# The projection to u of a hybrid encoder layer: three blocks of split products become unsplit fp32 products

**Trace summary.** One profiled execution on the slowest core, in us unless ns is written; L12 is line 12 of the kernel. 1 busy time (PEld: TensorE's weight loads), 2 busy tenths in 40 slices (PEclk: granted clock), 3 DMA queues, 4 the chain that ended last, 5 costly groups with the idle time before them and its releaser, 6 DMA issues.

```text
span 551.2 us, 7965 instructions; the slowest of 8 cores (538.7 to 551.2 us)
## 1 busy us (share of the span) xinstructions
PE 507.0 (92%) x3080; PEld 420.5 (76%) x3080; DVE 267.1 (48%) x658; ACT 265.0 (48%) x496; POOL 166.1 (30%) x82
## 2 busy tenths in 40 slices
PE   6997889998959989699899997799999999999995
PEld 4446667876747768588699743799999999988884
DVE  4089957929995999999912002421212212100004
ACT  3475464787543136497536312643434434353332
POOL 1300000000000000000000001558788887899880
PEclk8998998999888998799999899799999999999998
DMA  7677746814827460320040153335555555557622
GB/s 218 219 251 239 236 145 207 262 35 130 162 61 213 131 179 21 71 68 10 8 147 1 36 192 133 136 110 174 179 188 191 179 177 182 191 186 232 192 78 76
DMA packets 48310, 80.54 MB, mean 146 GB/s; under 512 B 23872, under 2 KB 29184, under 8 KB 48144
## 3 DMA queue, kind: packets, MB, share of 16 engines
q1 hardware_dynamic: 45680, 70.33, 40.6%
q10 hardware_dynamic: 2592, 9.70, 5.7%
HBM read 74.22 MB, written 5.80 MB: 145 GB/s over the span
## 4 chain that ended last, share of the span: by engine, by line
PE 60%; DVE 31%; DMA 4%; ACT 3%; issue 2%; SPq 0%; DVEq 0%; ACTq 0%
PE ps L1334 40%; PE ps L1564 5%; DVE t L400 3%; DVE t L403 3%; DVE t L401 3%; PE ps L1589 3%; DVE s_sb L404 2%; DMA raw<-in_w_units 2%; PE ps L1391 2%; PE ps L1496 2%; DVE x_lo L825 2%; DMA raw<-in_x_units 1%; PE ps L1587 1%; PE ps L1433 1%; PE ps L1635 1%
## 5 line engine op out<-in xcount | busy, mean ns | idle before, releaser
L430 POOL TENSOR_TENSOR w_lo<-raw,w_hi 128x1024 fp32r<-128x1024 f32 x66 | 158.3, 2419 | 357.5 <-ACT w_hi L492 357.5
L1334 PE MATMUL ps<-t_hi,w_hi 128*128 128x256 f32 x352 | 100.1, 284 | 0.0
L1334 PE MATMUL ps<-t_lo,w_hi 128*128 128x256 f32 x352 | 99.4, 282 | 0.0
L1334 PE MATMUL ps<-t_hi,w_lo 128*128 128x256 f32 x352 | 98.6, 280 | 0.0
L492 ACT ACTIVATE w_hi<-raw 128x1024 fp32r<-128x1024 f32 x66 | 67.2, 1054 | 34.8 <-PE ps L1334 28.7
L1334 PEld LDWEIGHTS ps<-t_hi,w_lo 128*128 128x128 f32 x352 | 66.9, 190 | 0.0
L1334 PEld LDWEIGHTS ps<-t_lo,w_hi 128*128 128x128 f32 x352 | 66.1, 188 | 0.0
L1334 PEld LDWEIGHTS ps<-t_hi,w_hi 128*128 128x128 f32 x352 | 65.8, 187 | 0.1
L1516 PE MATMUL ps<-cin,diag 128*128 128x256 f32 x248 | 57.3, 393 | 2.1 <-ACT diag L666 2.0
L1315 DVE TENSOR_TENSOR act_t<-act_t,ps 128x256 f32<-128x256 f32 x22 | 9.3, 421 | 99.5 <-ACT act_t L769 99.5
L1516 PEld LDWEIGHTS ps<-cin,diag 128*128 128x128 f32 x248 | 48.5, 197 | 10.0 <-issue 2.1
(11 more groups left out here) (257 smaller groups left out, 851.3 us busy)
## 6 DMA issues: line engine op xcount, KB each, us to landing
raw<-in_w_units SPq DMA_DIRECT2D x87, 512.0 KB, 4.0
rows<-in_x_rows ACTq DMA_DIRECT2D x16, 512.0 KB, 5.4
raw<-in_x_units SPq DMA_DIRECT2D x15, 512.0 KB, 5.5
u_scratch<-u_st SPq DMA_DIRECT2D x16, 256.0 KB, 3.1
u_sb<-u_scratch SPq DMA_DIRECT2D x16, 256.0 KB, 4.7
m_in<-t_scratch SPq DMA_DIRECT2D x32, 64.0 KB, 2.3
x_cols<-in_x_columns ACTq DMA_DIRECT2D x1, 1152.0 KB, 5.2
xb<-in_x_own SPq DMA_DIRECT2D x2, 512.0 KB, 3.7
```

The lines of the kernel that those rows point to most:

```text
L430: engine.tensor_tensor(w_lo[:, i % RING, :], raw[:, n % RAW, :], w_hi[:, i % RING, :].bitcast(F32), ALU.subtract).then_inc(split_done[i % ...
L1334: last = pe_.matmul(o, l, r, start=start and n == 0, stop=stop and n == 2)
```

**Starting point.**

| what | value |
|---|---|
| median of three runs | 553.53 us |
| profiled execution, its span on the slowest core | 551.2 us |
| TensorE busy | 507.0 us (92%) |
| VectorE busy | 267.1 us (48%) |
| ScalarE busy | 265.0 us (48%) |
| GpSimd busy | 166.1 us (30%) |
| 31 to 160 us: TensorE busy, granted clock | 113.2 of 129 us, 0.91 to 1.00 |
| 186 to 275 us: VectorE busy | 85.1 of 89 us |
| mean DMA rate over the span | 146 GB/s |

**Task.**

```python
h = rms_norm(x, mix_norm_pre)              # x * rsqrt(mean(x*x) + 1e-6) * g
proj = h @ w_in                            # 1024 -> 1536 columns
conv_val, conv_gate, u = proj[:, :512], proj[:, 512:1024], proj[:, 1024:]
c = silu(layer_norm(depthwise_conv(conv_val * sigmoid(conv_gate))))
s = s5_mixer(u)                            # 32 groups, 64 complex states, both directions
x = x + rms_norm(concat(c, s) @ w_out)
h = rms_norm(x, ffn_norm_pre)
x = x + rms_norm((silu(h @ w_gate) * (h @ w_up)) @ w_down)
```

**Modification.** All 32 steps now run the code of block 0: the scaled weights w_s times raw x, four unsplit fp32 products a step. x_hi, x_lo and the high and low parts of these weights are no longer made. TensorE waits for the load of x itself, and a raw buffer is loaded again once TensorE has read it (x_used). u_st and t_hi stay where they were in memory. The split of the weights of the feed-forward part stays, and so does the order of all other work. The diff, cut to its core (further lines that only call low_x or low_w are left out; all are removed):

```diff
-        x_hi, x_lo, u_st, t_hi, t_lo, diag, cols = over(
-            [("x_hi", [P, XR, UB], F32R), ("x_lo", [P, XR, UB], F32R), ("u_st", [P, CT, UB])],
+        _, u_st, t_hi, t_lo, diag, cols = over(
+            [("before_u", [P, 2 * XR * UB]), ("u_st", [P, CT, UB])],
             [("t_hi", [P, KD, TOK], F32R), ("t_lo", [P, KD, TOK], F32R), ("diag", [P, DR, CT, P])],
...
-                if step < KD:
-                    return x_used[step % XR], step // XR + 1
-                return x_lo_done[step % XR], (step - KD) // XR + 1
+                return x_used[step % XR], step // XR + 1
             if i < W_VG:
-                return whi_done[i], 2
+                return s["scaled_done"], 2 * i + 2
...
-            return 2 if i < W_VG else 3 + (i - W_FFN) // RING
+            return 1 + (i - W_FFN) // RING
...
                 act.activation(w_s[:, i, cols], raw[:, at % RAW, cols], ACT.Copy, scale=g_mix[:, n:n + 1])\
                     .then_inc(s["scaled_done"], 1)
-                act.activation(w_hi[:, i, cols], raw[:, at % RAW, cols], ACT.Copy, scale=g_mix[:, n:n + 1])\
-                    .then_inc(whi_done[i], 1)
...
-            def x_hi_step(n):
-
-                at = place["x", n // 2]
-                act.wait_ge(raw_landed[at % RAW], 16 * (at // RAW + 1))
-                if n >= KD + XR:
-                    act.wait_ge(x_used[n % XR], n // XR)
-                act.activation(x_hi[:, n % XR, :], raw[:, at % RAW, n % 2 * UB:(n % 2 + 1) * UB], ACT.Copy)\
-                    .then_inc(x_hi_done[n % XR], 1)
...
-                (scale_w if n < KD else x_hi_step)(n)
+                if n < KD:
+                    scale_w(n)
...
-            def low_x(n):
-
-                at = place["x", n // 2] % RAW
-                v.wait_ge(x_hi_done[n % XR], (n - KD) // XR + 1)
-                v.tensor_tensor(x_lo[:, n % XR, :], raw[:, at, n % 2 * UB:(n % 2 + 1) * UB],
-                                x_hi[:, n % XR, :].bitcast(F32), ALU.subtract).then_inc(x_lo_done[n % XR], 1)
-
-            def low_w(n):
-
-                i, cols = n // 2, slice(n % 2 * UB, (n % 2 + 1) * UB)
-                v.wait_ge(whi_done[i], n % 2 + 1)
-                v.wait_ge(x_used[n % XR], n // XR + 1)
-                v.tensor_tensor(w_lo[:, i, cols], w_s[:, i, cols], w_hi[:, i, cols].bitcast(F32),
-                                ALU.subtract).then_inc(split_done[i], 1)
...
             discretise_2()
             discretise_3()
-            low_w(5)
-            low_x(11)
             rstd_diagonals(0)
-            low_w(6)
             real_products(0)
-            low_w(7)
-            low_x(12)
             imaginary_products(0)
-            low_x(13)
             own_and_right_rstd()
             scale_u(0)
-            low_x(14)
             real_products(1)
-            low_x(15)
...
-            def project_first_u(n):
-
+            def project_u(n):
+
+                b, kd = divmod(n, KD)
                 at = place["x", n // 2] % RAW
-                pe_.wait_ge(s["scaled_done"], n + 1)
+                if b == 0:
+                    pe_.wait_ge(s["scaled_done"], n + 1)
                 pe_.wait_ge(*((s["x_first"], 16) if n == 0 else (raw_landed[at], 16 * (place["x", n // 2] // RAW + 1))))
-                for m in range(CT):
-                    last = pe_.matmul(ps[:, m, :], w_s[:, W_U + n // 2, u_cols(n, m)],
-                                      raw[:, at, n % 2 * UB:(n % 2 + 1) * UB], start=n == 0, stop=n == KD - 1)
-                    if n == KD - 1 and m < CT - 1:
-                        last.then_inc(s["u_ready"], 1)
-                last.then_inc(x_used[n % XR], 1)
-
-            def project_u(n):
-
-                b, kd = divmod(n, KD)
-                unit = W_U + kd // 2
-                if b == 1:
-                    pe_.wait_ge(split_done[unit], kd % 2 + 1)
-                pe_.wait_ge(x_lo_done[n % XR], (n - KD) // XR + 1)
                 for m in range(CT):
                     if kd == 0 and b:
                         pe_.wait_ge(s["u_raw"], CT * (b - 1) + m + 1)
-                    cols = u_cols(kd, m)
-
-                    last = split_product(ps[:, m, :], (w_hi[:, unit, cols], w_lo[:, unit, cols]),
-                                         (x_hi[:, n % XR, :], x_lo[:, n % XR, :]), True, kd == 0, kd == KD - 1)
+                    last = pe_.matmul(ps[:, m, :], w_s[:, W_U + kd // 2, u_cols(kd, m)],
+                                      raw[:, at, n % 2 * UB:(n % 2 + 1) * UB], start=kd == 0, stop=kd == KD - 1)
                     if kd == KD - 1 and m < CT - 1:
                         last.then_inc(s["u_ready"], 1)
                 last.then_inc(x_used[n % XR], 1)
...
-                (project_u if n >= KD else project_first_u)(n)
+                project_u(n)
```

More of the change, by code:

```diff
@@ L232, in hybrid_encoder @@
         whi_done, split_done, used = sems("whi_done", RING), sems("split_done", RING), sems("used", RING)
-        x_hi_done, x_lo_done, x_used = sems("x_hi_done", XR), sems("x_lo_done", XR), sems("x_used", XR)
+        x_used = sems("x_used", XR)
         rows_landed = sems("rows_landed", 2)
@@ L929, in discretise_2 @@
                 tt_ahead(ar1, ar1, c1, ALU.add)
-                low_w(0)
                 v.wait_ge(s["dve_chain"], made[0])
@@ L945, in discretise_2 @@
                 link(v.tensor_scalar(ar, ar1, 1.0, None, ALU.add), False)
-                low_w(1)
                 v.wait_ge(s["dve_chain"], made[0])
                 over_h = lambda a: a.unsqueeze(2).broadcast_to([P, G, H])
-                low_x(KD)
                 cmul(bb[:, 0], bb[:, 1], over_h(qr), over_h(qi), b_in[:, 0], b_in[:, 1], [P, G, H])
-                low_w(2)
-                low_x(KD + 1)
             def discretise_3():
@@ L965, in discretise_3 @@
                     n *= 2
-                low_w(3)
-                low_w(4)
-                low_x(KD + 2)
                 for ri in range(2):
@@ L1120, in _ @@
             discretise_3()
-            low_w(5)
-            low_x(11)
             rstd_diagonals(0)
-            low_w(6)
             real_products(0)
-            low_w(7)
-            low_x(12)
             imaginary_products(0)
-            low_x(13)
             own_and_right_rstd()
             scale_u(0)
-            low_x(14)
             real_products(1)
-            low_x(15)
             imaginary_products(1)
-            low_x(16)
             rstd_diagonals(1)
-            low_x(17)
             real_products(2)
-            low_x(18)
             imaginary_products(2)
-            low_x(19)
-            low_x(20)
             scale_u(1)
             real_products(3)
-            low_x(21)
             imaginary_products(3)
-            low_x(22)
             rstd_diagonals(2)
-            low_x(23)
             powers_for_f()
             doubled_powers(range(0, LEVELS + 1))
-            low_x(24)
             chunk_powers()
-            low_x(25)
-            low_x(26)
             rstd_diagonals(3)
             fold(0, range(LEVELS - 1, LEVELS - 3, -1))
-            low_x(27)
             scale_u(2)
             fold(0, range(LEVELS - 3, -1, -1))
-            low_x(28)
             fold(1, range(LEVELS - 1, LEVELS - 3, -1))
-            low_x(29)
             fold(1, range(LEVELS - 3, -1, -1))
             add_d()
-            low_x(30)
             output_matrices(0)
-            low_x(31)
             fold(2, range(LEVELS - 1, LEVELS - 3, -1))
@@ L1383, in _ @@
             u_cols = lambda kd, m: slice(kd % 2 * CW + m * P, kd % 2 * CW + (m + 1) * P)
-            def project_first_u(n):
-                at = place["x", n // 2] % RAW
-                pe_.wait_ge(s["scaled_done"], n + 1)
-                pe_.wait_ge(*((s["x_first"], 16) if n == 0 else (raw_landed[at], 16 * (place["x", n // 2] // RAW + 1))))
-                for m in range(CT):
-                    last = pe_.matmul(ps[:, m, :], w_s[:, W_U + n // 2, u_cols(n, m)],
-                                      raw[:, at, n % 2 * UB:(n % 2 + 1) * UB], start=n == 0, stop=n == KD - 1)
-                    if n == KD - 1 and m < CT - 1:
-                        last.then_inc(s["u_ready"], 1)
-                last.then_inc(x_used[n % XR], 1)
             def project_u(n):
                 b, kd = divmod(n, KD)
-                unit = W_U + kd // 2
-                if b == 1:
-                    pe_.wait_ge(split_done[unit], kd % 2 + 1)
-                pe_.wait_ge(x_lo_done[n % XR], (n - KD) // XR + 1)
+                at = place["x", n // 2] % RAW
+                if b == 0:
+                    pe_.wait_ge(s["scaled_done"], n + 1)
+                pe_.wait_ge(*((s["x_first"], 16) if n == 0 else (raw_landed[at], 16 * (place["x", n // 2] // RAW + 1))))
                 for m in range(CT):
```

**After the run.** Faster: a run takes 1.3% less time than it did.

The changed kernel took 546.66 us (median of four runs, 544.93 to 547.42). The kernel before, in the four runs taken with it, took 555.11 us (551.12 to 581.28). The other three runs of the kernel before have a median of 553.53 us. The ratio, changed to before, is 0.9865, 95% interval 0.9816 to 0.9914: faster by 1.35%. The profiled execution of the changed kernel spans 544.2 us on its slowest core, against 551.2 before.

A forecast was written before the change was run, and what follows sets the result against it. TensorE and VectorE were taken to bind by turns in the projection. Longer products (+15.1), removed waits (-15.8) and low clock (-7) gave -7.7 us at step 31's end; 6 us kept from 553.5 gave 547.5 us, range 540 to 556.

The forecast's parts named there:

- holding the raw buffers longer would bring no wait: In the projection to u, four raw x buffers hold eight steps, over 27 us, so no wait for DMA was expected.
- how the gain is passed on: After step 31, VectorE, freed of 21.8 us, starts columns, gates and folds earlier; 6 us kept, states only about 2 us earlier.
- Longer products: In 24 projection steps, four unsplit products take 3.43 us where 12 split ones take 2.80: 15.1 us added.
- Waits removed: From block 0's end to step 31's, TensorE no longer waits 12.8 us for x_lo and 3.0 for rstd diagonals: -15.8 us.
- Low clock after waits: After four waits in the projection, TensorE's first step took 4.54 us against 2.80 undisturbed; 7 us saved without them.
- The sum at the end of step 31: At the end of the projection to u: 15.1 - 15.8 - 7 = -7.7 us.
- A slower kernel: Unsplit projection steps take 3.7 us and the low clock stays: some 6 us slower, 559.5 us; slower by over 1%: 0.12.

**Why the prediction was right, and which steps of it were not.**

The prediction was 547.5 us with a range of 540 to 556; the kernel took 546.66, faster by 1.35% (interval of the ratio 0.9816 to 0.9914). The sum was right in its large terms. Two steps were not: that holding the raw buffers longer would bring no wait, and how the gain is passed on.

**Main cause.** The change is faster because the low parts are no longer made. With the split products kept and only the low parts left out (of the result too), the kernel took 540.9 us, 0.9765 of before. ScalarE's 32 copies, which the change drops as well, are still made there, so the gain does not need them; they were not tested by themselves. The unsplit products themselves are a price: alone, with VectorE's work and the waits kept, they made the mean span of four cores of one chip 9.6 us longer (558.4 against 548.8 us). And of what the missing low parts give, most comes through the length of VectorE's queue, not through TensorE's waits for the low parts. With 32 subtractions of the same size put back, whose results nobody reads, the kernel took 551.0 us, 0.9953 of before: about two thirds of the gain was gone (1.35% became 0.47%), although TensorE needed as long from step 16 to the end of the projection as in the changed kernel (78.9 us from the first transpose behind step 16). Its columns came 3.0 us later, and TensorE waited 1.7 to 2.7 us for them, which it does on no core of the changed kernel. A smaller part was lost ahead of step 16, where TensorE waited for the diagonals of the norm's row factor, which VectorE makes in the same queue (up to 2.2 us on a core; from the end of block 0 to that transpose the mean of the cores was 0.8 us longer). Five of the 32, between the first fold of the scan and the normalised columns, delayed the columns by the whole 3.0 us from that transpose on; the other 27 moved them by 0.2 us. The likely reason, argued from the trace of the changed kernel and not tested apart, is that VectorE has idle time there: it waited 15.6 us for the first transposes and 11.2 us for the first states:

```profile
DVE gg_even L386 <- PE ps L1360: 15.6, 1, 15.6
DVE t L398 <- ACT sw L573: 11.2, 1, 11.2
```

**Longer products: +15.1 us for 24 steps, right.** The forecast was 3.43 us a step against 2.80, from block 0 of the trace before. Measured: 3.44 us, so 24 x 0.64 = 15.4 us. A step is four products of 512 columns, so one takes 0.86 us; the Trainium skill's page "FP8 and Floating Point Precision", section "TensorE Precision Notes", says that true fp32 takes four passes through the array. The trace agrees: by that, as an estimate, 4 x 512 columns at 2.4 GHz, the granted clock of 1.00 there, are 0.853 us.

**Waits removed: -15.8 us, right but for a new one.** The waits for x_lo and for the rstd diagonals are gone from TensorE's list. I also said that holding the raw buffers longer would bring no wait for DMA. It brought one, of 2.0 us ahead of step 16 (0.8 to 2.0 us on the eight cores), by another way than missing data. The program puts its loads and stores into one DMA queue in order: a store of u stands behind a load, and the load now waits until TensorE has used the buffer. The scaled block was ready at 53.9 us and its store issued at 61.4. With that store one load earlier the wait vanished on all eight cores, TensorE came from the end of block 0 to the first transpose behind step 16 in 32.5 us instead of 34.6, and the kernel took 543.87 us (how much the whole kernel gains is not settled: its interval overlaps that of the changed one).

**Low clock after waits: -7 us, right.** In the kernel before, TensorE was busy 104.1 us of the 119.9 from the end of block 0 to the end of step 31, with granted clocks of 0.90 to 0.96 in the parts that held waits. In the changed one it was busy 111.5 of 113.5 us at a clock of 1.00. With the 15.4 us of longer steps added, the old work would be 119.4 us, so by this estimate the low clock had cost 8.0 us; the granted clocks of the four parts, each times its length, give 6.7 us. The low level, 1.2 GHz in place of 2.4, came within 1.3 us of the end of four of the six waits (3.0, 3.5, 2.1 and 4.3 us long), and not behind the other two (2.2 and 0.6 us). Products of 512 columns stood 0.43 us apart right behind a wait and 0.23 us later on. The Trainium skill's page "TensorE: Matmul & The Clock Gate", section "Wait — 56ns, not 53.3ns?", gives 426.7 ns from start to start at 512 columns while the array is cold and 215.7 ns once warm; the first agrees with the trace, and for the second the trace has 0.23 us with fp32r operands, and the trace decides.

**The sum at the end of step 31: -7.7 us, measured -6.7.** This is the mean of the eight cores, from the end of block 0 (120.2 us before, 113.5 after); on the slowest cores it is -6.4. The step that was off is the new wait, 1.4 us in the mean; the others cancel to within a us. All of it came behind step 16: up to the first transpose there the two kernels needed the same (34.5 and 34.6 us).

**How the gain is passed on: the step that failed.** I wrote that VectorE, freed of 21.8 us, starts the columns, gates and folds that much earlier, and kept 6 us because the folds wait for states which come only about 2 us earlier. The states did not come earlier at all (from the first transpose behind step 16 to the first fold: 50.0 us in both). The columns began only 3.0 us earlier, since VectorE was then in the folds and the F matrices, busy 32.8 us of the 34.4 from 124.0 to 158.4: only the five subtractions that had stood there, 0.6 us each, were saved. The other part comes behind the columns. Before, TensorE was not free for the value gates until 4.9 us after the columns began, after it 1.1 us. So the scan was done 5.5 us earlier: 3.0 us of it were lost again with the 32 subtractions put back, and 2.5 us stayed. Some is given back there: TensorE waits 0.4 to 2.9 us for weights whose load stands behind the store of u's last block. The 6 us were about the right size for a reason that was only in part the right one, so that size is partly luck.

**A slower kernel** (some 6 us) I had held possible if the unsplit steps took 3.7 us, the convolution's mean rate, and the low clock stayed. Neither came: 3.44 us, and clock 1.00.

**What to carry to other kernels.**

When a helper's work (here the low parts) is dropped, count separately what its consumer waited for and where it stood in its engine's queue: only the part of the queue that has no slack downstream passes on, and spare operations whose results nobody reads measure this at once, if one also looks at what their queue makes later (here the diagonals). Dearer products can pay when they take work from an engine that is full; but the price is real (about 1% here), and a cheaper way to the same relief is worth more. When a buffer is released by another engine than before, look at everything that stands in the same in-order queue behind the loads, not only at the loads.

**What the runs showed that I had not expected.**

- In the changed kernel VectorE was on the chain from 124 us to the columns at 158 us, busy 32.8 of 34.4 us; ahead of that 27 further subtractions, some 16 us of work at 0.6 us each, moved the columns by 0.2 us, counted from the first transpose behind step 16. By its busy share, 48% over the span before, none of this is to be seen.
- Short waits cost TensorE almost half as much again: 15.8 us of idle time went with 6.7 to 8.0 us of slower work behind it, two estimates from the same trace.
- The eight cores run in two groups. At the first transpose behind step 16 they stood at 68 to 71 and at 74 us in the kernel before, and at 68 to 70 and 74 us in the changed one, and it is not always the same cores. A core of the later group is the slowest, so single executions of either kernel are compared by marks within a core.
